# Exponent of a softmax row as one instruction over three score banks, and the value product in two equal halves

## The diff under test

The three exponent instructions of a row become one, over the three banks at once, and its semaphore `sc_exp` counts rows instead of banks. So the scores of the next row wait once, ahead of bank 0, for the whole exponent, where they waited for each bank by itself. The value product of a pair is cut after 4 of its 8 key tiles, where it was cut after 5: the two halves were 15 and 10 matmuls and are 12 and 13. Its wait on `pt_lo` follows the new cut.

```diff
                 for b in parts:
-                    if i:
-                        pe.wait_ge(S["sc_exp"], 3 * i - 2 + b)
+                    if i and not b:
+                        pe.wait_ge(S["sc_exp"], i)
...
             def turn_probs(i, groups=range(3)):
-                pe.wait_ge(S["sc_exp"], 3 * i + 3)
+                pe.wait_ge(S["sc_exp"], i + 1)
...
+                pe.wait_ge(S["pt_lo"], 6 * p + (6 if part else 4))
                 if part == 0:
-                    pe.wait_ge(S["pt_lo"], 6 * (p + 1))
...
-                for kt in (range(5), range(5, TT))[part]:
+                for kt in (range(4), range(4, TT))[part]:
...
                 act.wait_ge(S["sc_max"], i + 1)
-                for b in range(3):
-                    act.activation(PR[:, i % 2, KPART * b:KPART * (b + 1)], PB[:, b, 0:KPART], ACT.Exp,
-                                   bias=NB[:, i % 2:i % 2 + 1], scale=-1.0).then_inc(S["sc_exp"], 1)
+                act.activation(PR[:, i % 2, :].rearrange("p (b k) -> p b k", k=KPART), PB[:, 0:3, 0:KPART], ACT.Exp,
+                               bias=NB[:, i % 2:i % 2 + 1], scale=-1.0).then_inc(S["sc_exp"], 1)
```

## The program it belongs to

```python
def gqa_block(q_blk, k, v):
    s = jnp.einsum('bkgqd,bksd->bkgqs', q_blk, k).astype(jnp.float32) * (HEAD_DIM ** -0.5)
    p = jax.nn.softmax(s, axis=-1)
    return jnp.einsum('bkgqs,bksd->bkgqd', p.astype(v.dtype), v)
```

## Baseline

| What | Value |
|---|---|
| Time, median of 3 runs (lowest to highest) | 2025.19 us (2024.04 to 2026.53) |
| The profiled execution: its own time, its span | 2023.87 us, 2021.9 us |
| Whole span: PE, DVE, ACT, POOL busy | 98%, 63%, 49%, 38% |
| Stretch 340 to 480 us (inside the attention stage): PE, DVE, ACT busy, of 140 us | 140.00, 123.24, 128.58 us |
| Granted TensorE clock in that stretch | 1.00 |
| First and last start of an exponent (L1838, 192 instructions) | 265.8 us, 498.4 us |

### Profiler output for the unedited kernel

How to read it: one execution, slowest core, us unless ns; L and a number is a source line. 1 busy time by engine, 2 the same in 40 slices (tenths; PEclk the granted TensorE clock), 3 DMA queues, 4 the chain that set the end, 5 groups by cost and what they waited for, 6 DMA issues and landing times.

```text
span 2021.9 us, 27547 instructions
## 1 busy us (share of the span) xinstructions
PE 1984.7 (98%) x10172; PEld 1653.9 (82%) x10172; DVE 1269.9 (63%) x1892; ACT 998.3 (49%) x1812; POOL 771.9 (38%) x647
## 2 busy tenths in 40 slices
PE   8999999999999999999999999999899999999998
PEld 7888889999777888888888888888788888877886
DVE  5765758888253375766757565089544444449887
ACT  5442259998142364554546532163544444445454
POOL 2332422223333222222223154408987777751000
PEclk9999999999999999999999999999999999999999
DMA  5212120100232121121212353341322222258664
GB/s 161 61 53 73 62 70 12 51 12 10 93 136 75 53 67 49 55 67 57 72 51 94 106 171 122 114 146 53 94 83 73 92 84 73 73 194 269 212 210 172
DMA packets 165438, 190.77 MB, mean 94 GB/s; under 512 B 9243, under 2 KB 115255, under 8 KB 165319
## 3 DMA queue, kind: packets, MB, share of 16 engines
q1 hardware_dynamic: 142743, 133.88, 21.2%
q10 hardware_dynamic: 22576, 55.33, 7.7%
HBM read 148.28 MB, written 40.89 MB: 94 GB/s over the span
## 4 chain that ended last, share of the span: by engine, by line
PE 84%; DVE 9%; issue 2%; ACT 2%; SPq 1%; DMA 1%; POOL 0%; ACTq 0%; DVEq 0%; POOLq 0%
PE psum L1310 18%; PE psum L937 17%; PE psum L939 16%; PE psum L938 16%; PE psum L1206 3%; PE psum L1218 3%; PE psum L1349 2%; PE psum L1237 1%; PE psum L1238 1%; PE psum L1239 1%; PE psum L1366 1%; DVE softplus_part L2640 1%; PE psum L1365 1%; PE psum L1334 1%; PE psum L1333 1%
## 5 line engine op out<-in xcount | busy, mean ns | idle before, releaser
L1310 PE MATMUL psum<-h,w_ring 128*128 128x512 f32 x1728 | 430.6, 399 | 0.7 <-ACT v L1885 0.7
L1310 PEld LDWEIGHTS psum<-h,w_ring 128*128 128x128 f32 x1728 | 314.6, 188 | 67.2 <-ACT v L1885 1.1
L780 POOL TENSOR_TENSOR w_ring<-w_staging,zero 128x8 fp32r<-128x8 f32 x88 | 33.7, 383 | 765.5 <-PE psum L1310 338.1
L783 POOL TENSOR_TENSOR w_ring<-w_staging,w_ring 128x1024 fp32r<-128x1024 f32 (+1 forms) x88 | 223.3, 2538 | 7.3
L2821 DVE TENSOR_TENSOR psum<-psum,product 128x512 f32<-128x512 f32 x80 | 55.7, 698 | 191.3 <-PE psum L939 163.7
L937 PE MATMUL psum<-ffn_in_sums,w_ring 128*128 128x512 f32 x320 | 127.1, 397 | 4.4 <-DVE ffn_in_sums L2795 2.5
L939 PE MATMUL psum<-ffn_in_sums,w_ring 128*128 128x512 f32 x320 | 126.6, 396 | 0.0
L938 PE MATMUL psum<-ffn_in_sums,w_ring 128*128 128x512 f32 x320 | 126.2, 394 | 0.0
L2652 DVE TENSOR_TENSOR stick_w_t<-psum,stick_w_t 128x512 fp32r<-128x512 f32 (+3 forms) x96 | 53.4, 557 | 115.1 <-ACT stick_w_t L1962 114.8
L937 PE MATMUL psum<-w_ring,ffn_split 128*128 128x512 f32 x308 | 122.4, 398 | 0.7 <-POOL w_ring L916 0.6
L939 PE MATMUL psum<-w_ring,ffn_split 128*128 128x512 f32 x308 | 121.9, 396 | 0.0
(11 more groups left out here) (356 smaller groups left out, 5461.9 us busy)
## 6 DMA issues: line engine op xcount, KB each, us to landing
w_staging<-in_w_in SPq DMA_DIRECT2D x57, 512.0 KB, 3.9
w_down_raw<-in_w_down SPq DMA_DIRECT2D x66, 256.0 KB, 3.5
w_staging<-in_w_up SPq DMA_DIRECT2D x24, 512.0 KB, 4.0
w_staging<-scratch_ffn_mid SPq DMA_DIRECT2D x45, 256.0 KB, 3.4
scratch_ffn_mid<-ffn_mid SPq DMA_DIRECT2D x22, 512.0 KB, 2.6
ffn_mid_again<-scratch_ffn_mid SPq DMA_DIRECT2D x43, 256.0 KB, 3.3
w_raw<-in_w_up SPq DMA_DIRECT2D x20, 512.0 KB, 5.2
w_staging<-in_w_out SPq DMA_DIRECT2D x16, 512.0 KB, 3.8
```

Of the source, the lines that this page charges most:

```text
L783: pool.tensor_tensor(lo[:, 0:width], WS[:, s, 0:width], plain(hi[:, 0:width]), ALU.subtract).then_inc(S["w_split"], 1)
L1310: ins = pe.matmul(mix_bank(h), (sl if x == 2 else sh)[:, P * k:P * k + P], ml if x == 1 else mh, start=m == 0, stop=m == UNIT // 2 - 1)
```

## Measured

Run time went up by 0.93%.

The changed kernel takes 2043.94 us (median of 4 runs, 2041.71 to 2045.18) against 2025.83 us for the kernel before, measured beside it. The ratio is 1.0093, with a 95% interval of 1.0081 to 1.0105. It is slower by 18 us.

What follows compares the result with a forecast made beforehand. A loop through ScalarE was taken to bound each attention row: 2.52 us scores to exponent, 1.10 us exponent, 0.05 to 0.15 us to next scores, 3.67 to 3.77 against 3.54 us. Over 62 rows this adds 8 to 14 us: 2036 us, range 2019 to 2047.

Steps and rivals of the forecast that it cites:

- a loop through ScalarE: Attention stage: scores, minimum, exponent, next scores decide every second row of 3.54 us; after the change 3.67 to 3.77 us.
- The exponent: ScalarE, attention stage: one instruction over 1044 columns estimated at 1.10 us against 1.43 us for three, freeing about 0.33 us.
- equal halves: Value product on PE: cutting it evenly does not help, since the ScalarE loop does not pass through it; no gain counted.
- the 2.52 us from the scores to the exponent: Attention stage: time from scores' start to next exponent, read from the old profile and used as part of the new loop.
- The other side: Attention stage: if PE and ScalarE set the pace, rows about 3.35 us, 12 us gained, 2013 us; chance of faster 0.16.

## Afterwards

### Why the prediction was right, and where its size fell short

**The main cause: the score banks are released late.** There is one set of three score banks. With three exponents the next row's scores could start when the first third had been read, about 0.55 us into a row's exponents; with one exponent they start at its end, after 1.13 us. When only this wait was put into the kernel before, with its three exponents kept, the time rose from 2025.70 to 2061.64 us, by 36 us. The single exponent then gives 18 us back, because it takes 1.13 us where three take 1.43 us: the kernel with the late release, one exponent and the old cut of the value product took 2043.70 us. The two add up to the measured loss of 18 us (2043.94 against 2025.83 us). When the exponent was cut in two, so that two banks came free after 0.84 us, the time was back at 2024.99 us (with the even halves in it, which alone took the kernel before to 2021.44 us).

**The direction was right, and for the reason given.** The prediction said that in every second row a loop through ScalarE decided (scores, minimum, exponent, next scores), that the change would make the loop longer in spite of a shorter exponent, and that it would become the limit in every row. After the change each row's scores start 0.05 us behind the end of the exponent before them, and the chain of work that ended last runs through ScalarE, where before it stayed on TensorE in the stretch that was shown. The short waits of every second row before the change lie inside busy records and so do not show in that chain. That they were there is seen from the even cut of the value product: put into the kernel before alone, it took away the wait for the first bank and made the kernel 4 us faster.

**The exponent was sized well.** It was estimated at 1.10 us and took 1.13 us. "ScalarE: Activation LUTs" of the Trainium skill, section "What ACT_TABLE_LOAD costs", gives about 280 ns + 0.833 ns a column for an instruction whose bias is a pointer to one value a partition; an estimate by that page is 570, 860 and 1150 ns for 348, 696 and 1044 columns. The traces agree within 25 ns: 552, 840 and 1127 ns.

**The value product was judged rightly, but for this kernel only.** The prediction said that its equal halves do not help, since the loop does not pass through it. With or without them the changed kernel takes the same (2043.94 and 2043.70 us, ratios 1.0093 and 1.0092 to the kernel before). In the kernel before they help: alone they took it from 2025.70 to 2021.44 us. There the halves of 15 and 10 matmuls made rows of two kinds: behind the short half the scores came early and waited for the exponent (0.60 us from its start to theirs, 408.83 to 409.43), behind the long half they came later than the exponent needed (1.01 us, 405.30 to 406.31). With even halves they started 0.67 us or more behind the exponent's start once the stage was running, and no longer waited for its first third. The late release hid this gain as well.

**The step that was mis-sized is the 2.52 us from the scores to the exponent.** The prediction read it from one row of the kernel before and carried it over unchanged, which gave 3.67 to 3.77 us a row and 8 to 14 us in all. The row that was read had scores that did not wait. Before the change:

```profile
405.30 1.44 ACT L1838 ACTIVATE probs<-psum,minus_max 128x348 f32<-128x348 f32 x3
...
406.20 0.19 PEld L1206 LDWEIGHTS psum<-k_hi_hi,q_stack 128*128 128x128 f32 x1
...
406.31 0.32 PE L1206 MATMUL psum<-k_hi_hi,q_stack 128*128 128x348 f32 x1
...
406.47 0.32 PE L1206 MATMUL psum<-k_lo_lo,q_stack 128*128 128x348 f32 x1
...
407.70 0.71 PE L1218 MATMUL psum<-ident,probs 128*128 128x128 f32 x5
...
407.75 1.19 ACT L1803 ACTIVATE probs_t<-psum 128x512 fp32r<-128x512 f32 x2
```

After the change:

```profile
401.33 0.19 PEld L1206 LDWEIGHTS psum<-k_hi_hi,q_stack 128*128 128x128 f32 x1 [0.52 <-ACT probs L1837]
401.33 0.42 PE L1206 MATMUL psum<-k_hi_hi,q_stack 128*128 128x348 f32 x1 [0.32 <-ACT probs L1837]
...
401.60 0.32 PE L1206 MATMUL psum<-k_lo_lo,q_stack 128*128 128x348 f32 x1
...
402.82 0.71 PE L1218 MATMUL psum<-ident,probs 128*128 128x128 f32 x5
...
403.46 0.60 ACT L1803 ACTIVATE probs_t<-psum 128x512 fp32r<-128x512 f32 x1 [0.16 <-PE psum L1218]
```

Before, the weight load (PEld) of the first score matmul started 0.11 us ahead of the matmul. After, both wait for the exponent and start together. The next score matmul then follows after 0.27 us instead of 0.16 us, and the second group of transposes starts 1.49 us behind the scores (402.82 - 401.33) instead of 1.39 us (407.70 - 406.31). From there both rows run alike: ScalarE's second copy ends 1.24 us after that group began (at 408.94 and at 404.06), and the exponent begins 0.11 us before the copy's end. So a wait ahead of the scores made the way to the exponent 0.10 us longer, 2.62 us. In most rows of the changed kernel it is 2.63 us. It is 2.63 us in most rows as well where three exponents release late, so the new instruction has no part in it.

**What else the sum lacked.** The exponent took 0.03 us more than estimated. In 12 of the 64 rows it began only behind the second copy's end, 0.13 us later than in the others; the same rows were late in the kernel before, and why is open. On average a row took 3.84 us against 3.56 us, 0.28 us more where 0.13 to 0.23 us were forecast. The first rows of the stage, up to the 7th exponent, lost another 2.2 us, which the prediction did not count. The kernel that leaves out the minimum over the third bank took 1.5 us less for them than the changed kernel, so most of this seems to lie with the minimum; no run shows it alone.

**Of the two branches from the scores to the exponent, the one through the transposes and their copies ends last.** That is shown from both sides. When VectorE left out the minimum over the third bank, the minimum was ready 0.62 us before the exponent, and the time stayed at 2041.29 us, against 2043.94 us with it. When ScalarE's second copy was made 0.21 us shorter, the time fell to 2032.95 us. The row that was read looks the same: there too the second copy ended 1.24 us behind the start of the second transposes.

**The other side did not come.** A rival in the prediction said that with less work for ScalarE and even halves a row would fall to about 3.35 us. ScalarE's busy time did fall, from 128.58 to 108.07 us of a stretch of 140 us. Part of this is that fewer rows fit into the stretch; for one row it is about 3.26 us before and 2.97 us after (an estimate from 3.54 and 3.85 us a row there). Under the late release the shorter exponent does count, as the 18 us above show; the rest of the time saved became waiting, and no run here turned it into a kernel faster than before.

### What to carry to other kernels

When several instructions on one buffer are merged into one, ask what each of them released by itself, and who was waiting for it. One instruction for three saved time on its own engine (here 0.30 us a row), but the engine that waited lost the overlap (here 36 us over the stage). Merging less far, two banks and one, won the loss back, but was still about 3.5 us slower than three instructions in the kernel with even halves (2024.99 and 2021.44 us). Bank 0 alone with banks 1 and 2 merged, or a second set of score banks, was not run. When the length of a loop is read from a row of the old trace, see whether that row started without a wait: work that ran ahead of its start there, here a weight load, joins the loop once the start has to wait (here 0.10 us a row).

### What the runs showed that was not expected

TensorE's busy time hides much of its waiting. In the stretch of 140 us it counted as busy for 140.00 us before and 133.62 us after, so 6.4 us of waiting appear. But a row took 3.85 us on average there, where it took 3.54 us, and over the 36 rows that fit into the stretch that is 11 us. The starts of the score matmuls showed the loss, and the busy share little more than half of it.

An even split of TensorE's work was worth a few microseconds by itself in the kernel before, where TensorE waited in every second row only: rows of 3.97 and 3.12 us became 3.36 and 3.69 us, and the kernel became 0.21% faster.
